# A one-by-one matmul of 24 columns between the f32 products of layer 1's key, value and vs tiles

## The edit

In layer 1 (`if l`) a matmul with one row and one column of weights (a corner of the identity) and 24 columns of data stands ahead of each of these products, but for the first of the key and value tiles and the first of each vs tile. It accumulates into columns 448 to 471 of one row of the PSUM bank that the product before it wrote (key and value tiles: the bank about to be written from step 1 on); the products use at most 196 columns, so nobody reads it. That makes 63 in the key and value tiles and 60 in the vs tiles.

```diff
+PAUSE = (448, 472)
...
+                def pause(bank):
+
+                    if l:
+                        pe.matmul(bank[0:1, PAUSE[0]:PAUSE[1]], ident[0:1, 0:1], ident[0:1, 0:PAUSE[1] - PAUSE[0]], start=False, stop=False)
+
...
                     pe.wait_ge(h_ready, l * KT + k + 1)
                     for b in range(VS0):
+                        if k or b:
+                            pause(Z[b if k else b - 1])
                         mm = product(Z[b][:, 0:NCOL - kv0], n, k, kk * 4 + b, hf, columns(k, kv0))
...
                             pe.wait_ge(mix_ready, i + 1)
 
+                        if i:
+                            pause(Z[n % NZ])
                         mm = product(Z[n % NZ][:, 0:(NCOL - c0) * (2 if two else 1)], n, i, i % HK, i // HK,
                                      columns(i, c0) if n < OUT0 else mixers(i), two)
```

## The program it belongs to

```python
for l in range(DEPTH):                      # 2 layers, D_MODEL = 2048
    h = _rmsnorm(x, norm_pre[l])
    z = h @ w_in[l]                         # q | k | v | gate_A | x_B | gate_B | u | v_C | gate_C
    a = sliding_window_attention(q, k, v)   # window 128, sinks, rotary
    b = causal_pooling(x_B)                 # windows 2, 4, 8, 16
    c = u * spatial_mix(layernorm(v_C))     # chunks of 128 positions
    y = concat(a * silu(gate_A), b * silu(gate_B), c * silu(gate_C)) @ w_out[l]
    x = x + _rmsnorm(y, norm_post[l])
```

## The kernel as it stood

| | |
|---|---|
| median of 3 runs | 582.74 us (581.05 to 592.33) |
| profiled execution, its own time | 582.88 us |
| span of its slowest core (core 7) | 581.1 us |
| spans of the eight cores | 562.6 to 581.1 us |
| TensorE busy (share of the span) | 555.8 us (96%) |
| VectorE busy | 416.6 us (72%) |
| ScalarE busy | 375.2 us (65%) |
| HBM read | 125.63 MB |

### Profiler output for the unedited kernel

How to read it: one execution, slowest core, us unless ns; L and a number is a source line. 1 busy time by engine, 2 the same in 40 slices (tenths; PEclk the granted TensorE clock), 3 DMA queues, 4 the chain that set the end, 5 groups by cost and what they waited for, 6 DMA issues and landing times.

```text
span 581.1 us, 9008 instructions; the slowest of 8 cores (562.6 to 581.1 us)
## 1 busy us (share of the span) xinstructions
PE 555.8 (96%) x3242; PEld 466.5 (80%) x3242; DVE 416.6 (72%) x789; ACT 375.2 (65%) x708; POOL 0.5 (0%) x8
## 2 busy tenths in 40 slices
PE   7899899999999999999999999999999999998884
PEld 7898799988888889999999999996666555665442
DVE  1885768878877647877766658356999885788674
ACT  2773668867967765566655537356768785687661
POOL 0000000000000000000000000000000000000000
PEclk9999899999999999999999998888888877889997
DMA  6999777854454489998889765998999996899992
GB/s 140 288 301 177 260 206 209 215 191 149 135 144 144 133 167 177 256 238 221 228 204 254 182 169 140 277 282 224 281 292 313 313 279 189 241 203 304 325 275 50
DMA packets 62892, 127.48 MB, mean 219 GB/s; under 512 B 8404, under 2 KB 34532, under 8 KB 62780
## 3 DMA queue, kind: packets, MB, share of 16 engines
q1 hardware_dynamic: 62704, 126.89, 79.6%
q10 hardware_dynamic: 144, 0.02, 0.0%
HBM read 125.63 MB, written 1.77 MB: 219 GB/s over the span
## 4 chain that ended last, share of the span: by engine, by line
PE 80%; DMA 9%; DVE 4%; ACT 2%; issue 2%; SPq 2%; DVEq 0%; ACTq 0%
PE z L869 27%; PE z L874 13%; DMA w<-in_w_units 8%; PE z L866 7%; PE z L848 6%; PE z L850 6%; PE z L849 6%; PE side L736 2%; DVE w_lo L1255 2%; PE side L674 2%; ACT w_hi L974 2%; PE side L754 2%; PE side L755 2%; DMA mix<-in_w_units 2%; SPq L543 1%
## 5 line engine op out<-in xcount | busy, mean ns | idle before, releaser
L1255 DVE TENSOR_TENSOR w_lo<-w,w_hi 128x1024 fp32r<-128x1024 f32 (+1 forms) x159 | 192.8, 1219 | 74.5 <-ACT w_hi L974 72.1
L974 ACT ACTIVATE w_hi<-w 128x1024 fp32r<-128x1024 f32 (+1 forms) x159 | 167.1, 1052 | 67.3 <-PE z L874 28.9
L874 PE MATMUL z<-hs,w_lo 128*128 128x196 f32 (+3 forms) x768 | 201.6, 262 | 0.0
L869 PE MATMUL z<-hs,w_hi 128*128 128x392 f32 (+1 forms) x640 | 195.9, 370 | 0.0
L874 PEld LDWEIGHTS z<-hs,w_lo 128*128 128x128 f32 x768 | 147.8, 192 | 0.0
L869 PEld LDWEIGHTS z<-hs,w_hi 128*128 128x128 f32 x640 | 120.2, 188 | 7.2 <-issue 6.8
L848 PE MATMUL z<-w_hi,h 128*68 128x512 f32 (+1 forms) x128 | 57.4, 448 | 0.2 <-DVE w_lo L1255 0.2
L849 PE MATMUL z<-w_lo,h 128*68 128x512 f32 (+1 forms) x128 | 55.4, 433 | 0.0
L850 PE MATMUL z<-w_hi,h 128*68 128x512 f32 (+1 forms) x128 | 55.4, 432 | 0.0
L872 PE MATMUL z<-hs,w_hi 128*128 128x324 f32 (+1 forms) x128 | 40.3, 315 | 9.0 <-DVE w_lo L1255 2.9
L873 PE MATMUL z<-hs,w_hi 128*128 128x324 f32 (+1 forms) x128 | 39.5, 308 | 0.0
(11 more groups left out here) (198 smaller groups left out, 797.0 us busy)
## 6 DMA issues: line engine op xcount, KB each, us to landing
w<-in_w_units SPq DMA_DIRECT2D x168, 512.0 KB, 6.3
x<-in_w_units SPq DMA_DIRECT2D x22, 512.0 KB, 12.3
mix<-in_w_units SPq DMA_DIRECT2D x22, 512.0 KB, 8.6
vn<-in_w_units SPq DMA_DIRECT2D x11, 512.0 KB, 9.8
x<-in_xt SPq DMA_DIRECT2D x7, 324.0 KB, 10.5
w<-in_w_units SPq DMA_DIRECT2D x2, 256.0 KB, 6.8
poolw<-in_pool_w SPq DMA_DIRECT2D x2, 256.0 KB
lnp<-in_ln_g SPq DMA_DIRECT2D x2, 256.0 KB
```

The source lines that it names most:

```text
L869: pe.matmul(out, hi, rhs(None), start=(i == 0), stop=False)
L874: return pe.matmul(out, lo, rhs(0), start=False, stop=(i == KT - 1))
L974: act.activation(w_hi[WHERE[(l, n, hf)]][:, c:HK, :], w[slot][:, c:HK, :], ACT.Copy).then_inc(w_hi_ready, 1)
L1255: dve.tensor_tensor(w_lo[WHERE[at]][:, c:HK, :], w[LANDS[at][0]][:, c:HK, :], w_hi[WHERE[at]][:, c:HK, :].bitcast(F32), ALU.subtract).then ...
```

## Timing with the edit

Run time went up by 8.8%.

With the pauses the kernel takes 633.18 us (median of 5 runs, 627.38 to 640.98) against 592.25 us before (5 runs, 581.05 to 594.63). The ratio is 1.088 with an interval from 1.079 to 1.097, 8.8% slower. In some executions the cores of one die are granted a lower clock and the kernel takes longer; the ratio leaves these out, and so differs from that of the two medians, and since all three executions behind the 580.8 us of the first three experiments are of that kind, which makes a difference from them come out too small, the experiments are judged by their stages first and by the kernel's time second. Of some 582 us the 8.8% are about 51 us. The forecast of 586 us (574 to 595, within 2%) missed it.

The account below looks back on a forecast made before the run. TensorE was taken as the limit in layer 1's key, value and vs tiles. 575 us of a core without the low clock, plus 16 for pauses, minus 5 absorbed by landed weights, gave 586 us, range 574 to 595.

Parts of the forecast that it names:

- What the pause costs: Layer 1's key, value and vs tiles: one pause 0.06 to 0.18 us, likely 0.13; 123 make 16 us on TensorE.
- the forecast's 0.24 us: Layer 1's tiles: a plain f32 product leaves two records of 119 ns at 132 columns, about 0.24 us a product.
- The 0.36 us: Two one-column products, weights of 68 and 84 columns, hold TensorE from 378.94 to 379.30 us; basis of the pause's price.
- The clock: Same stage: pauses make TensorE less dense, so core 7's 0.81 clock stays away; gives back little, core 7 trailing by 6.1 us.
- What the longer stage gives back: Behind these tiles cores wait for weights; weights piling up meanwhile absorb about 5 of the 16 us, landing buffers being limited.
- TensorE is the limit in this stage: Layer 1's key, value and vs tiles: products stand back to back on core 3, with no waits interrupting them.
- the change only adds: It removes nothing and adds 63 tiny products among keys and values and 60 among vs tiles, on TensorE without idle time.
- a full clock gives little behind it: Behind these tiles undisturbed cores wait for weights anyway: core 3 has TensorE busy 12.01 of 16 us, VectorE 15.49, DMA 0.98.

Follow-up runs that it names:

- the first three experiments: Changed kernel with pauses in keys and values alone, 597.2 us; in vs tiles alone, 599.55 us; with whole-identity weights, 603.08 us; each against 580.8 us before.
- the five experiments: Those three, plus, in keys and values alone, two pauses in a row (596.34 us) and pause weights of 128 rows and one column (600.78 us), against 575.81 us before.

## Review

### Why the prediction was wrong

The main cause: each pause costs TensorE 0.33 us, on a stretch where TensorE alone sets the pace. 123 of them are 40.7 us of the 48 us by which layer 1's key, value and vs stage grew, from 37.4 to 85.5 us. Another 7.5 us come from the clock, which fell to half in the vs tiles. With the pauses in the keys and values alone, these took 42.5 us in place of 21.6 on all eight cores at full clock, and the kernel 597.2 us against 580.8; with the pauses in the vs tiles alone, these took 35.4 to 35.9 us in place of 15.7 on the six cores whose clock did not fall to half.

- **What the pause costs: the step that failed.** It was put at 0.13 us, from two small products of the kernel before that hold TensorE for 0.36 us together, less their weight loads. It is 0.33 us at both widths, so 123 of them are 40.7 us on TensorE and not 16. The price is the change of shape, from weights of 128 rows and columns to one and back. A second pause right behind the first costs 0.05 us. A pause with the whole 128 by 128 identity costs 0.22 us, and the kernel then took 603.08 us against 580.8 us. Weights of 128 rows and one column cost as much as one by one (product and pause take 0.67 and 0.66 us). The Trainium skill, in "TensorEngine Tiling (Array Packing)", Key Properties, says that a change of the tiling mode drains TensorE. The trace fits that, though no view names the mode: the pause's weight load starts only 0.23 us after the load before it has ended, together with the pause, and the product behind it lasts 0.53 in place of 0.33 us.
- **The trap in that estimate.** A product of 132 columns takes 0.225 us from start to start; the forecast's 0.24 us divided the length of a merged line, which counts more than that. The 0.36 us were counted from the first small product's start to the next large one's start, and one change there and back was spread over two small products. What they displace is read from the large ones around them: before, 78 records (39 products) of 0.1125 us between 374.57 and 383.90 us are 8.78 us of 9.33, so the pair cost 0.55 us. Less their four weight loads of 68 or 84 columns (an estimate of 0.26 us, from the 0.11 us that each of the two loads of a whole-identity pause cost) that leaves 0.29 us for one change, near the 0.28 us measured.
- **The clock.** The forecast expected thinner work to keep away the clock of 0.81 that two cores had before, and thought of no cost on that side. The profiled execution indeed shows 1.00 where those two cores had had 0.81, which had made their stage 43.9 and 44.1 us long in place of 37.4. Two experiments fit that expectation: with the pauses in the keys and values alone cores 2 to 7 fell to 0.81 only in the vs tiles, and with the pauses in the vs tiles alone they fell to it in the keys and values (core 4 once more 0.4 us behind its first vs product) and were back at 1.00 within 5 us of the first vs product. So few executions do not prove it, and the 6.7 us at stake are less than the other level cost. What was overlooked is the other level: 21.6 to 23.2 us after the first vs product all eight cores of the profiled execution stood at 0.50, 1.2 in place of 2.4 GHz, with TensorE "busy" throughout. The Trainium skill, in "TensorE: Matmul & The Clock Gate", What's actually happening, says that the clock follows how busy the engine has been. The shares in this trace do not show it: ahead of the fall weight loads filled 0.70 of the time, and in the keys and values, which kept 1.00 for 42 us, 0.58. What decides it stays open. With the pauses in the vs tiles alone two cores fell to half, 23 to 24 us into these tiles, and six did not in 35 us. Nor did every core fall with all 123 pauses: in each of the changed kernel's other four executions, one or two cores had a mean clock of 0.983 to 0.989 and spans of 604 to 608 us, and 24 us at half would alone take 0.02 off that mean.
- **What the longer stage gives back.** The forecast took off 5 us for weights that land meanwhile. None can be seen in the two traces: behind the stage the cores need 186.4 us on average (178.9 to 190.7) where they needed 184.0 (180.0 to 188.6). The DMA share in the stage falls from 0.65 and 0.98 to 0.53, 0.36 and 0.24, because the transfers of weights from HBM wait for landing buffers that TensorE's plain products still hold, 60.6 us on core 0 after against 14.4 us on core 3 before. Nor do landed weights get much further: ScalarE's next split waits for a buffer that TensorE has yet to read. The transfers' wait before, on core 3 from 348 to 386 us, then the waits after on core 0, the transfers' from 352 to 438 us, the others from 437 to 628 us (columns: who waited for whom, us in total, times, longest):

```profile
SPq L578 <- PE z L866: 14.4, 9, 3.0
...
SPq L580 <- PE z L873: 60.6, 13, 6.5
...
ACT w_hi L985 <- PE z L857: 44.2, 37, 22.5
DVE w_lo L1266 <- ACT w_hi L985: 35.5, 36, 2.6
```

  The split is held 22.5 us at the longest, into the start of the query products. At the first query product five halves of 512 KB were split on every core, where three to five had been before, so the next stage starts with at most two more, and VectorE, busy 19.26 of 20 us from 460 to 480 us on core 0, sets its pace with ScalarE. Something may come back all the same: in the traces of the five experiments the cores need 180.4 to 181.8 us on average behind the stage, though the cores of one trace lie up to 12 us apart. With the pauses in keys and values alone 16 of the stage's 21 us showed in the kernel, with all rows and one column 25 of 21, so an effect of up to some 5 us either way is not settled.
- **What held.** TensorE is the limit in this stage, the change only adds, and a full clock gives little behind it: before, cores 6 and 7, at 0.81 for most of it, needed 183.2 and 188.6 us there, the others 180 to 187.

### What to carry to other kernels

A small matmul between large ones is priced by what it displaces, not by its own length: measure the large ones before and behind it, and count the changes of weight shape rather than the columns. If a filler is wanted on TensorE, give it the shape of its neighbours, or set the fillers side by side; one weight in place of 16,384 made it 0.33 us instead of 0.22. And thinning the work of TensorE where it sets the pace can come with a lower clock as well, as here on all eight cores of one execution; "busy" in the profile does not show that, nor does the weight load's share, which was lower still in the keys and values at 1.00; the granted clock does.

### What the hardware showed beyond that

- The change between weights of 128 by 128 and of one column, there and back, cost about 0.28 us between f32 products at full clock. A pause cost the same 0.33 us beside 196 and beside 132 columns, and about the same whether the small weights had 1 or 128 rows.
- TensorE stood at 0.50 while the profile counts it busy for 20.2 of 20.2 us, and a product with its pause went from 0.56 to 0.90 us. No idle time of the engine stands ahead of the fall, where it was busy for 23.1 of 23.1 us; on six cores of another run the same pairs kept at least 0.81, and 1.00 at their end, for 35 us.
